# An encoder layer on one core: merged query and key loads, and the attention's softmax work dealt out anew among GpSimd, VectorE and ScalarE

**Profile.** How to read it: one execution, slowest core, us unless ns; L and a number is a source line. 1 busy time by engine, 2 the same in 40 slices (tenths; PEclk the granted TensorE clock), 3 DMA queues, 4 the chain that set the end, 5 groups by cost and what they waited for, 6 DMA issues and landing times.

```text
span 2715.8 us, 44912 instructions
## 1 busy us (share of the span) xinstructions
PE 2625.6 (97%) x18504; PEld 2085.4 (77%) x18504; DVE 1674.9 (62%) x2091; ACT 1369.8 (50%) x1800; POOL 501.9 (18%) x454
## 2 busy tenths in 40 slices
PE   9999999889999999988999999999999999999997
PEld 7888888667878788866777777777777777777775
DVE  7211321656655375667667776777667766777788
ACT  3111220675664443324655665566556655666674
POOL 2211120013333143410100110011001100111444
PEclk9999999899999999989999999999999999999999
DMA  7467784786676754446877877788878887878984
GB/s 251 170 196 218 238 269 126 165 279 241 214 250 225 244 167 137 134 193 236 289 290 286 302 287 299 278 302 288 307 270 302 285 307 287 308 280 329 355 323 140
DMA packets 238731, 683.60 MB, mean 252 GB/s; under 512 B 20465, under 2 KB 67064, under 8 KB 233408
## 3 DMA queue, kind: packets, MB, share of 16 engines
q1 hardware_dynamic: 220992, 630.59, 65.2%
q0 software_dynamic: 17536, 50.14, 6.6%
HBM read 576.67 MB, written 103.95 MB: 251 GB/s over the span
## 4 chain that ended last, share of the span: by engine, by line
PE 52%; DVE 1%; POOL 1%; ACT 1%; DMA 0%; issue 0%; ACTq 0%; DVEq 0%; POOLq 0%
PE moe_strip L2560 12%; PE moe_up L2575 4%; PE moe_down L2575 4%; PE moe_up L2576 4%; PE moe_up L2577 4%; PE moe_gate L2575 4%; PE moe_gate L2577 4%; PE moe_down L2577 4%; PE moe_gate L2576 4%; PE moe_down L2576 4%; PE moe_up L2497 1%; PE moe_turn L2533 1%; POOL moe_minus_mean L2379 0%; ACT pieces_high L2683 0%; PE moe_gate L2508 0%
## 5 line engine op out<-in xcount | busy, mean ns | idle before, releaser
L2791 DVE TENSOR_TENSOR pieces_low<-pieces_raw,pieces_high 128x1024 fp32r<-128x1024 f32 x768 | 893.9, 1220 | 348.6 <-PE moe_strip L2560 335.2
L2683 ACT ACTIVATE pieces_high<-pieces_raw 128x1024 fp32r<-128x1024 f32 x768 | 769.3, 1052 | 332.6 <-PE moe_up L2577 196.4
L2560 PE MATMUL moe_strip<-pieces_raw,pieces_xT_p 128*32 128x256 f32 x4096 | 227.9, 380 | 0.5 <-ACT pieces_xT_p L2695 0.5
L2575 PE MATMUL moe_gate<-pieces_high,pieces_xT 128*128 128x512 f32 x512 | 202.4, 395 | 1.8 <-DVE pieces_low L2791 1.1
L2575 PE MATMUL moe_down<-pieces_high,pieces_hdn 128*128 128x512 f32 x512 | 202.8, 396 | 0.2 <-DVE pieces_low L2791 0.2
L2575 PE MATMUL moe_up<-pieces_high,pieces_xT 128*128 128x512 f32 x512 | 202.9, 396 | 0.0
L2560 PEld LDWEIGHTS moe_strip<-pieces_raw,pieces_xT_p 128*32 128x32 f32 x4096 | 129.7, 110 | 93.8 <-issue 10.9
L2577 PE MATMUL moe_gate<-pieces_low,pieces_xT 128*128 128x512 f32 x512 | 199.6, 390 | 0.0
L2576 PE MATMUL moe_up<-pieces_high,pieces_xT 128*128 128x512 f32 x512 | 199.6, 390 | 0.0
L2577 PE MATMUL moe_down<-pieces_low,pieces_hdn 128*128 128x512 f32 x512 | 199.5, 390 | 0.0
L2576 PE MATMUL moe_gate<-pieces_high,pieces_xT 128*128 128x512 f32 x512 | 199.5, 390 | 0.0
(11 more groups left out here) (386 smaller groups left out, 5340.3 us busy)
## 6 DMA issues: line engine op xcount, KB each, us to landing
pieces_raw<-in_w_gate_e SPq DMA_DIRECT2D x128, 1024.0 KB, 5.6
pieces_raw<-in_w_up_e SPq DMA_DIRECT2D x128, 1024.0 KB, 7.2
pieces_raw<-in_w_down_e SPq DMA_DIRECT2D x128, 1024.0 KB, 5.4
bias_fx<-xs SPq DMA_DIRECT2D x40, 1024.0 KB, 5.2
fr_raw<-in_w_in SPq DMA_DIRECT2D x16, 1024.0 KB, 9.1
ws<-fr_late_split SPq DMA_DIRECT2D x32, 512.0 KB, 4.3
bias_fw<-ws SPq DMA_DIRECT2D x32, 512.0 KB, 8.6
mo_gates<-h SPq DMA_DIRECT2D x20, 512.0 KB, 4.4
```

Source lines behind the costliest of these rows:

```text
L2560: last = nc.tensor.matmul(strip_ps[j * CP:(j + 1) * CP, kind, :], x, raw[g % RAW][:, k * D + j * STRIP:k * D + (j + 1) * STRIP], start=sta ...
L2575: nc.tensor.matmul(to[:], x_k[:, kk, 0:CS], hi, start=(kk == 0), stop=False)
L2683: nc.scalar.activation(high[:, g % HI, cols], raw[g % RAW][:, cols], ACT.Copy).then_inc(hi_done, 1)
L2791: nc.vector.tensor_tensor(low[g % RAW][:, cols], raw[g % RAW][:, cols], high[:, g % HI, cols].bitcast(F32), ALU.subtract).then_inc(lo_done, 1)
```

**Starting point.**

| | before |
|---|---|
| median of 3 runs | 2715.78 us (2715.61 to 2718.63) |
| the profiled execution, its time | 2717.56 us |
| its span | 2715.8 us |
| TensorE matmul busy (share of the span) | 2625.6 us (97%) |
| VectorE, ScalarE, GpSimd busy | 1674.9, 1369.8, 501.9 us |
| attention stage, first to last matmul | about 472 to 588 us |

**Computes.**

```python
def neighbourhood_attention(q, k, v, rpb):
    ...
    def one(args):
        qb, kb, vb = args
        qg = qb.reshape(rows, GRID_W, H, dh)
        kg = kb.reshape(rows, GRID_W, H, dh)[row_idx]
        vg = vb.reshape(rows, GRID_W, H, dh)[row_idx]
        s = jnp.einsum('rqhd,rjkhd->hrqjk', qg, kg, preferred_element_type=jnp.float32) * scale + bias
        p = jax.nn.softmax(s.reshape(H, rows, GRID_W, kh * GRID_W), axis=-1)
        p = p.reshape(s.shape).astype(vb.dtype)
        o = jnp.einsum('hrqjk,rjkhd->rqhd', p, vg)
        return o.reshape(T, H, dh)

    return lax.map(one, (q, k, v))
```

**Change tried.** Each pair of heads is loaded with 6 DMAs instead of 12: the query's two parts go in one DMA, interleaved over 128 partitions, and each key part goes to all 128 partitions, every row twice, with one DMA. The order of the contraction changes in the same way for both operands. The normalisation of all tiles goes from VectorE to GpSimd, into whose order the regrouping of the next pair's queries is woven. The copies of the turned probabilities stay on ScalarE for even tiles and go to VectorE for odd ones, with a semaphore for each.

```diff
 def load_heads_of(...):
     for u in range(2):
         head = slice((2 * hp + u) * NA_DIM, (2 * hp + u + 1) * NA_DIM)
-        for half in range(2):
-            part = slice(half * NA_DIM, (half + 1) * NA_DIM)
-            sp.dma_start(q[part, u, :].bitcast(F32), qk[0, half, head, :]).then_inc(done, 16)
-            sp.dma_start(k_hi[part, u, :].bitcast(F32), qk[1, 0, head, :]).then_inc(done, 16)
-            sp.dma_start(k_lo[part, u, :].bitcast(F32), qk[1, 1, head, :]).then_inc(done, 16)
+        sp.dma_start(q[:, u, :].bitcast(F32), qk[0, :, head, :].rearrange("v d t -> d v t")).then_inc(done, 16)
+        for half, k in enumerate((k_hi, k_lo)):
+            sp.dma_start(k[:, u, :].bitcast(F32), qk[1, half, head, :].unsqueeze(1).to_broadcast([NA_DIM, 2, T]))\
+              .then_inc(done, 16)
...
             def _(pool):
-                for hp in range(NA_HEADS // 2):
+                def group(hp, u):
                     w = hp % 2
-                    if hp == 0:
-                        pool.wait_ge(pair_in, 16 * 12)
-                    else:
-                        pool.wait_ge(loaded[w], 16 * 12 * ((hp + 1) // 2))
-                    if hp >= 2:
-                        pool.wait_ge(qk_done, (hp - 1) * N)
-                    for u in range(2):
-                        nc.gpsimd.tensor_copy(q_blocks...).then_inc(q_grouped, 1)
+                    if u == 0:
+                        if hp == 0:
+                            pool.wait_ge(pair_in, 16 * 6)
+                        else:
+                            pool.wait_ge(loaded[w], 16 * 6 * ((hp + 1) // 2))
+                        if hp >= 2:
+                            pool.wait_ge(qk_done, (hp - 1) * N)
+                    nc.gpsimd.tensor_copy(q_blocks...).then_inc(q_grouped, 1)
+
+                def norm(g):
+                    n, count = g % SLOTS, count_of(g)
+                    pool.wait_ge(inverted, g // 2 + 1)
+                    nc.gpsimd.tensor_scalar(sc[:, n, 0:count], sc[:, n, 0:count], inv[:, n:n + 1], None, ALU.mult)\
+                      .then_inc(normed, 1)
+
+                for u in range(2):
+                    group(0, u)
+                for g in range(G):
+                    hp, left = g // N + 1, N - g % N
+                    if hp < NA_HEADS // 2 and left in (4, 2):
+                        group(hp, 2 - left // 2)
+                    norm(g)
...
             def _(pe):
...
                     if g >= TBANKS:
-                        pe.wait_ge(p_copied, g - TBANKS + 1)
+                        pe.wait_ge(p_copied[(g - TBANKS) % 2], (g - TBANKS) // 2 + 1)
...
-                    pe.wait_ge(p_copied, 2 * i + 2)
+                    for u in range(2):
+                        pe.wait_ge(p_copied[u], i + 1)
...
             def _(dve):
-                def norm(g):
-                    n, count = g % SLOTS, count_of(g)
-                    dve.wait_ge(inverted, g // 2 + 1)
-                    nc.vector.tensor_scalar(sc[:, n, 0:count], sc[:, n, 0:count], inv[:, n:n + 1], None, ALU.mult)\
-                      .then_inc(normed, 1)
+                def copy_p(g):
+                    dve.wait_ge(p_turned, g + 1)
+                    if g >= PSLOTS:
+                        dve.wait_ge(pv_done, (g - PSLOTS) // 2 + 1)
+                    nc.vector.tensor_copy(pT[:, g % PSLOTS, 0:count_of(g)], t_ps[g % TBANKS][:, 0:count_of(g)])\
+                      .then_inc(p_copied[1], 1)
...
                 for j in range(G // 2 + 4):
                     if j < G // 2:
                         bias(2 * j)
+                    if 1 <= j < G // 2 + 1:
+                        invert(j - 1)
+                    if 3 <= j < G // 2 + 3:
+                        copy_p(2 * (j - 3) + 1)
+                    if j < G // 2:
+                        bias(2 * j + 1)
                     if j >= 4:
                         copy_o(j - 4)
-                    if 1 <= j < G // 2 + 1:
-                        invert(j - 1)
-                        norm(2 * j - 2)
-                    if j < G // 2:
-                        bias(2 * j + 1)
-                    if 1 <= j < G // 2 + 1:
-                        norm(2 * j - 1)

             def _(act):
...
                 for g in range(G + 4):
-                    if g >= 4:
+                    if g >= 4 and g % 2 == 0:
                         copy_p(g - 4)
                     if g < G:
                         exp(g)
```

More of the change, by code:

```diff
@@ L713, in stage_attention @@
         qk_done, biased, exp_done, inverted, normed = (s.sem(n) for n in ("qk_done", "biased", "exp", "inverted", "normed"))
-        p_turned, p_copied, pv_done, o_copied = (s.sem(n) for n in ("p_turned", "p_copied", "pv_done", "o_copied"))
+        p_turned, pv_done, o_copied = (s.sem(n) for n in ("p_turned", "pv_done", "o_copied"))
+        p_copied = s.sems("p_copied", 2)
         q_grouped = s.sem("q_grouped")
@@ L770, in _ @@
             def _(pool):
-                for hp in range(NA_HEADS // 2):
+                def group(hp, u):
                     w = hp % 2
-                    if hp == 0:
-                        pool.wait_ge(pair_in, 16 * 12)
-                    else:
-                        pool.wait_ge(loaded[w], 16 * 12 * ((hp + 1) // 2))
-                    if hp >= 2:
-                        pool.wait_ge(qk_done, (hp - 1) * N)
-                    for u in range(2):
-                        nc.gpsimd.tensor_copy(q_blocks[:, w, u].rearrange("p (b r c) -> p b r c", r=GRID_H, c=BLOCK_W),
-                                              column_blocks(q[w][:, u])).then_inc(q_grouped, 1)
+                    if u == 0:
[5 more added lines that the diff above has]
+                            pool.wait_ge(qk_done, (hp - 1) * N)
+                    nc.gpsimd.tensor_copy(q_blocks[:, w, u].rearrange("p (b r c) -> p b r c", r=GRID_H, c=BLOCK_W),
+                                          column_blocks(q[w][:, u])).then_inc(q_grouped, 1)
+                def norm(g):
[10 more added lines that the diff above has]
+                    norm(g)
             @block.tensor
@@ L788, in scores @@
                     if g == 0:
-                        pe.wait_ge(pair_in, 16 * 12)
+                        pe.wait_ge(pair_in, 16 * 6)
                     if g % N == 0 and hp >= 1:
-                        pe.wait_ge(loaded[w], 16 * 12 * ((hp + 1) // 2))
+                        pe.wait_ge(loaded[w], 16 * 6 * ((hp + 1) // 2))
                     if g >= SBANKS:
@@ L904, in copy_p @@
                     nc.scalar.activation(pT[:, g % PSLOTS, 0:count_of(g)], t_ps[g % TBANKS][:, 0:count_of(g)], ACT.Copy)\
-                      .then_inc(p_copied, 1)
+                      .then_inc(p_copied[0], 1)
                 for g in range(G + 4):
-                    if g >= 4:
+                    if g >= 4 and g % 2 == 0:
                         copy_p(g - 4)
```

**Outcome.** New time over old: 1.0038, so close to no change.

| | before | after |
|---|---|---|
| median (6 runs each, same chip) | 2716.46 us (2715.61 to 2721.06) | 2728.31 us (2723.91 to 2729.51) |
| ratio after / before | | 1.0038, 95% interval 1.0025 to 1.0051 |
| the profiled execution, its time (span) | 2717.56 us (2715.8) | 2728.18 us (2726.4) |
| end of the attention's last value product | 588.6 us | 597.5 us |

The kernel became 12 us slower, where 24 us faster was forecast. Nine of the 11 us between the two profiled executions lie in the attention stage.

The account below looks back on a forecast made before the run. The prediction took query and key loads to set the attention stage's pace. Waits 15 us, low clock 7 us and division of work 2 us summed to 24 us, giving 2692 us, range 2685 to 2705 (faster 0.86).

Parts of the forecast that it names:

- The loads: Attention stage, query and key loads: writing all 128 partitions gives 408 GB/s instead of 218, a pair's load 10 us, not 18.
- 15 us of waits: Start of head pairs 1, 2 and 3: TensorE's waits for queries and keys (10.0 and 5.3 us) should go, -15 us.
- the clock term: After each of three load waits the granted clock was low (0.77 over 530 to 540 us), 2.3 us lost each: -7 us.
- The division of work: Attention steps: normalisation to GpSimd, half of ScalarE's copies to VectorE; gives little, 0.05 us on each of 40 steps: -2 us.
- GpSimd's price: GpSimd's normalising multiply in attention: 0.4 to 0.8 us for 384 elements, so two tiles fit a step of 2.2 us.
- The rival that it named: Attention: GpSimd's multiply over 1.3 us, sharing access with VectorE; 40 steps grow 0.8 us, waits partly gone: 2725 us (slower: 0.06).

**Why the prediction was wrong.**

**The main cause.** The changed kernel is 34 us slower than it would be with its merged loads alone (2728.3 against 2694.7 us), mostly because VectorE's list of work was put in an order that ties TensorE's value products to the end of it. The values of one step share one PSUM buffer with those of the step before, so they wait until VectorE has copied the output out. The change set this copy behind the step's second bias, and put a copy of the turned probabilities between the biases; the second bias needs scores that TensorE makes only just before those values. So scores, two biases, two copies and values follow one another in a closed loop, and the next scores stand behind the values. A step of two 384-key tiles took 3.42 us where it takes 2.45 us with the merged loads alone. With both copies moved ahead of the biases, and nothing else touched, the kernel took 2708.1 us, 20 us less. The other 14 us, GpSimd's multiply, show only behind that: with half of each tile multiplied as well, the kernel took 2694.0 us.

**The loads: right.** The prediction said that the loads of 64 partitions run at half the rate (218 against 408 GB/s), that a pair's load would take 10 us instead of 18, and that 15 us of waits and 7 us of low clock would go. With the merged loads put into the kernel before, alone, it took 2694.7 us, 22.9 us less, with 404 GB/s while a pair's loads ran, no wait for a query or key load, and the clock in full at the pair starts. Before, the 10 us windows behind the three waits were at 0.83, 0.77 and 0.73, 6.7 us in all, so the clock term, read from one window and taken three times, was right too. The Trainium skill, "SBUF — State Buffer", section "Door 1: The DMA port swizzle", says that the rate depends on how many of the 16 ports the partitions reach; by its formula a block of 64 reaches half of them. The traces agree: 218 GB/s into blocks of 64 partitions, 399 into all 128. The merged loads are also half as many and twice as large, which no run separates; but the DMA engines were busy throughout in both windows (share 1.02 and 0.99), so gaps between the loads do not account for the half rate.

**The division of work: wrong, and this is the step that failed.** The prediction gave the move of the normalisation to GpSimd and of half of the copies to VectorE -2 us, since TensorE was busy 9.89 of 10 us and "so this gives little". That reads a full engine as a limit on the gain, and takes for granted that it stays full. Only prices were added up; where the pieces stand in each engine's list was not looked at, though the diff showed the output copy moving from behind the first bias to the end. On the merged loads the division costs 33.6 us: about 20 by the order (2728.3 to 2708.1 us), and the rest by GpSimd's multiply. Of the 20, about 14 come back when the output copy alone returns to its old place (2714.4 us). The gain itself stayed out: with the order mended and only half of each tile multiplied the kernel took 2694.0 us, as much as with the merged loads alone.

**GpSimd's price: mis-sized, and not the main cause.** The prediction put the multiply between 0.4 and 0.8 us for 384 elements; it took 1.245 us. The rival that it named (over 1.3 us a tile would lengthen each step) thus had nearly the price, and its 2725 us came near the time, but for another reason. The mean step did grow by 0.8 us, as the rival has it (3.03 us against 2.23 with the merged loads alone), and the load waits went in full; yet with half of each tile multiplied, GpSimd worked 33 us less and the kernel took 2727.3 us, no better. Only once the order was mended did the same halving count, 2708.1 to 2694.0 us. That the multiply is slow because it shares access with VectorE, the rival's reason, is not shown: it took 1244 to 1248 ns in all four kernels that kept it whole, with VectorE's work ordered in three ways beside it. With the order mended, two tiles at 1.245 us (2.49 us) are slightly more than TensorE's step of 2.45 us, and the regrouping of the queries (1.04 us twice a pair) comes on top. The Trainium skill, "GPSIMD Engine Reference", section "4.1 Engine selection", advises VectorE for elementwise work and calls GpSimd's one-input operations roughly line-rate; the cast of 1024 elements in 1.04 us agrees with that (1.0 ns an element, against 1.1 of VectorE's multiply, 0.419 us for 384), the multiply by a per-partition factor does not (1.245 us for 384).

**The two parts do not add.** Loads alone: -22.9 us. Division of work with the old loads: 2731.9 us, +14.4 us. Together: +11.9 us and not -8.5. A step of some 3 us leaves a pair about 31 us, nearly enough for the old load, so the faster load had little left to save. With the old loads GpSimd's regrouping still waited 5.8 us for them, and the attention ended 5.7 us later than in the changed kernel; by the medians the merged loads were worth 2.5 us there, against 22.9 in the kernel before.

**What to carry to other kernels.**

When work is moved between engines, follow one step around: for each wait of the engine that sets the pace, ask what stands ahead of its releaser in the releaser's own list, and whether that needs something from the same step. A copy that frees a single buffer belongs ahead of work that waits for this step's results. An engine that is busy 99% of the time before a change is a bound on what the change can win, not on what it can lose; and two parts of a change that act on the same loop are to be measured apart.

**What the runs showed of the hardware.**

- GpSimd's multiply of a tile by a per-partition factor (f32, in place) took 606, 765, 925 and 1245 ns for 128, 192, 256 and 384 elements a partition (whole and halved tiles): by a line through these, an estimate, about 2.5 ns an element and 0.29 us besides, while its cast of 1024 elements took 1.04 us.
- Loads of which two in three bring each DRAM row to two neighbouring partitions ran as fast as plain loads of 128 partitions: 399 GB/s in the changed kernel (510 to 520 us), against 382 in its window of the recurrence's loads (570 to 580 us).
